# Value rows of 64 middle tokens: summed by TensorE, or scaled by ScalarE and added by GpSimd

**Profile.** One profiled execution on the slowest core, in us unless ns is written; L12 is line 12 of the kernel. 1 busy time (PEld: TensorE's weight loads), 2 busy tenths in 40 slices (PEclk: granted clock), 3 DMA queues, 4 the chain that ended last, 5 costly groups with the idle time before them and its releaser, 6 DMA issues.

```text
span 4145.1 us, 61650 instructions
## 1 busy us (share of the span) xinstructions
PE 4067.2 (98%) x25385; PEld 3641.3 (88%) x25385; DVE 2833.5 (68%) x3874; ACT 1104.0 (27%) x1382; POOL 1398.6 (34%) x1166
## 2 busy tenths in 40 slices
PE   8999999999999999999999999999989999999999
PEld 8999888888999999999999999999967777777777
DVE  5342465442434357798898887888778888888888
ACT  3111352222212121222322222222222222222223
POOL 1112000122000011035577777778034333334320
PEclk9999999999999999999999999999999999999999
DMA  7433228996465545356789999999889999999996
GB/s 205 124 101 104 87 66 210 266 279 212 149 213 193 181 99 112 82 130 131 189 188 281 294 294 287 299 291 293 265 320 353 359 352 356 355 359 349 363 333 233
DMA packets 588394, 969.76 MB, mean 234 GB/s; under 512 B 103618, under 2 KB 399042, under 8 KB 553673
## 3 DMA queue, kind: packets, MB, share of 16 engines
q1 hardware_dynamic: 345344, 415.28, 34.3%
q0 software_dynamic: 134192, 405.57, 30.4%
q10 hardware_dynamic: 108576, 144.97, 12.1%
HBM read 875.20 MB, written 85.95 MB: 232 GB/s over the span
## 4 chain that ended last, share of the span: by engine, by line
PE 89%; DMA 4%; DVE 4%; issue 1%; ACT 1%; SPq 1%; ACTq 0%; DVEq 0%
PE pair L2406 30%; PE pair L2059 28%; PE pair L2464 23%; DMA k_page<-in_cache_k_dram 3%; PE quad L2059 2%; PE quad L2452 1%; DVE h_rows L1937 1%; PE quad L2038 1%; DVE v_lo L1917 1%; PE quad L2380 0%; SPq L593 0%; DMA a_back<-gelu_dram 0%; ACT w_hi L950 0%; DVE kT_page L1577 0%; PE pair L2093 0%
## 5 line engine op out<-in xcount | busy, mean ns | idle before, releaser
L2406 PE MATMUL pair<-act_hi,w_hi 128*128 128x448 f32 x2048 | 749.3, 366 | 0.0
L2406 PE MATMUL pair<-act_hi,w_lo 128*128 128x448 f32 x2048 | 748.6, 366 | 0.0
L2406 PE MATMUL pair<-act_lo,w_hi 128*128 128x448 f32 x2048 | 748.5, 365 | 0.0
L844 POOL DMA_INDIRECT gmat_dram<-g_val,g_idx x384 | 646.5, 1684 | 260.7 <-issue 117.0
L2059 PE MATMUL pair<-act_hi,w_hi 128*128 128x288 f32 x3264 | 717.8, 302 | 13.2 <-ACT tmp L1060 4.8
L2059 PE MATMUL pair<-act_hi,w_lo 128*128 128x288 f32 x3264 | 701.3, 297 | 0.0
L2059 PE MATMUL pair<-act_lo,w_hi 128*128 128x288 f32 x3264 | 699.9, 296 | 0.0
L2464 PE MATMUL pair<-v_hi,wx_hi 128*128 128x512 f32 x1512 | 596.2, 394 | 18.6 <-issue 9.5
L1363 DVE TENSOR_TENSOR w_lo<-w_raw,w_hi 128x2048 fp32r<-128x2048 f32 x102 | 233.2, 2286 | 556.8 <-ACT w_hi L950 556.7
L2464 PE MATMUL pair<-v_hi,wx_lo 128*128 128x512 f32 x1512 | 589.9, 390 | 0.0
L2464 PE MATMUL pair<-v_lo,wx_hi 128*128 128x512 f32 x1512 | 589.1, 390 | 0.0
(11 more groups left out here) (320 smaller groups left out, 5098.1 us busy)
## 6 DMA issues: line engine op xcount, KB each, us to landing
v_raw<-in_peer_v_dram SPq DMA_DIRECT2D x256, 512.0 KB, 7.6
w_raw<-in_peer_u_dram SPq DMA_DIRECT2D x262, 256.0 KB, 6.0
w_raw<-in_peer_u_dram ACTq DMA_DIRECT2D x250, 256.0 KB, 7.5
w_raw<-in_w_in_dram SPq DMA_DIRECT2D x44, 1024.0 KB, 6.5
k_page<-in_cache_k_dram SPq DMA_DIRECT2D x256, 128.0 KB
gelu_dram<-tmp SPq DMA_DIRECT2D x128, 224.0 KB, 12.2
gmat_dram<-zeros SPq DMA_DIRECT2D x48, 512.0 KB, 7.5
a_back<-gelu_dram ACTq DMA_DIRECT2D x128, 192.0 KB, 5.4
```

The source lines that it names most:

```text
L844: pool.indirect_dma_start(out=gmat_cells, out_offset=bass.IndirectOffsetOnAxis(ap=g_idx[:, b, n:n + 1], axis=0), in_=g_val[:, b, n:n + 1], ...
L2406: op = m_(pair[0][:, n % 2, 0:TU], w[n % 2][:, k, :], x[:, k, 0:TU], start=(k == 0 and i == 0), stop=(k == KD - 1 and i == 2))
```

**Old kernel.**

| what | value |
|---|---|
| median of 3 runs | 4151.56 us (4147.97 to 4151.63) |
| profiled execution, time | 4146.85 us |
| profiled execution, span | 4145.1 us |
| TensorE busy, share of the span | 4067.2 us, 98% |
| VectorE busy | 2833.5 us, 68% |
| ScalarE busy | 1104.0 us, 27% |
| GpSimd busy | 1398.6 us, 34% |
| chain that ended last, TensorE's share | 89% |

**Reference program.**

```python
act = jax.nn.gelu(jnp.einsum('nd,nhkd->nhk', h, u[experts]).astype(jnp.float32), approximate=False)
return jnp.einsum('nhk,nhkd->nd', (gate * act).astype(h.dtype), v[experts])
# y = h + that sum; then the last norm: y = rms_norm(y, norm_f_g)
```

**Modification.** The 64 middle tokens get the token on the partition too: partition p below 64 holds slots 0 to 63 of token 384 + p, partition 64 + p its slots 64 to 127. There are 64 steps. In each, GpSimd gathers one row of 2,048 elements for each partition into one of two buffers, ScalarE scales it in place by one weight per partition, and GpSimd adds it to `mid_rows`. `expert_sums`, three transposes of keys on TensorE and their copies are gone; the keys are moved to the other 64 partitions by a DMA. At the end a DMA moves the upper half of `mid_rows` down and VectorE adds it.

```diff
+N_MID = PK // 2
+MID_RING, MID_BATCH = 2, 4
+MID_AT = {S_RING + 9 * m // 5: m for m in range(N_MID)}
+SCALE_AT = {(g, half): [m for m in range(N_MID) if (g, -6 * half) <= (lambda p: (p[0], -6 if p[1] < 6 else 0))(SUMS[9 * m // 5]) <= (g, -6 * half)]
+            for g in range(1, N_VG) for half in range(2)}
...
+            def gather_mid(m):
+                pool.indirect_dma_start(out=m_rows[m % MID_RING][:, :], out_offset=None, in_=v_rows,
+                                        in_offset=bass.IndirectOffsetOnAxis(ap=mid_slot[:, m:m + 1], axis=0)
+                                        ).then_inc(m_in[m % MID_RING], 16)
...
+            def add_mid(m):
+                b = m // MID_BATCH
+                pool.wait_ge(mid_scaled, MID_SCALED + m + 1)
...
+                g.tensor_tensor(mid_rows[:, :], m_rows[m % MID_RING][:, :], mid_rows[:, :], ALU.add).then_inc(mid_done, 1)
+                if m % MID_BATCH == 1 and b + 2 < N_MID // MID_BATCH:
+                    gather_cells(b + 2)
+                pool.wait_ge(mid_done, m + 1)
+                if m + MID_RING < N_MID:
+                    gather_mid(m + MID_RING)
...
             for i in range(S_RING, PK + S_RING):
                 if i < PK:
                     pool.wait_ge(s_done, S_DONE + i - S_RING + 1)
                     gather_slot(i)
-                if i in ROWS_AT:
-                    q, k = ROWS_AT[i]
...
+                if i in MID_AT:
+                    add_mid(MID_AT[i])
+                    if MID_AT[i] == N_MID - 1:
+                        pool.dma_start(m_rows[0][0:NS, :], mid_rows[NS:P, :]).then_inc(mid_in, 16)
...
+            def scale_mid(m):
+                act.wait_ge(mid_wval, m // MID_BATCH + 2)
+                act.wait_ge(m_in[m % MID_RING], M_IN + 16 * (m // MID_RING + 1))
+                a.mul(m_rows[m % MID_RING][:, :], m_rows[m % MID_RING][:, :], mid_w[:, m:m + 1]).then_inc(mid_scaled, 1)
...
-            def expert_sums(q):
-                b, half = divmod(q, 2)
-                pe.wait_ge(e_wval, b * 2 + 2)
-                for j in range(COLS):
-                    pe.wait_ge(e_in[j], 16 * (q + 1) + E_IN)
-                for c in range(2):
-                    for j in range(COLS):
-                        op = m_(pair[2 + half][quadrant(j), c, :], e_w[b % 2][:, j, :],
-                                e_rows[j][:, c * 512:(c + 1) * 512], start=(b == 0), stop=True, skip_group_check=True)
-                op.then_inc(e_mm, 1)
...
                     if d == N_STEP // 2:
                         pe.wait_ge(v_lod, V_AT[ns[-1], 1] + 1)
-                    if (g, d) in SP_STEP:
-                        expert_sums(SP_STEP.index((g, d)))
                     pe.wait_ge(acc_done, g * N_STEP + d - 3)
```

More of the change, by code:

```diff
@@ L61 @@
 N_DENSE = TV // P
-SP_N = 16
 BLOCKS = TV // P
@@ L65 @@
 N_STEP = BLOCKS * D // CUT
-SP_STEP = [divmod(2 * N_STEP + 3 + 21 * q // 2, N_STEP) for q in range(2 * SP_N)]
-SP_LAST = SP_STEP[-1][0]
 V_GROUPS = [(0, 1), (2, 3, 4), (5, 6, 7)] + [tuple(range(n, n + 4)) for n in range(8, N_U, 4)]
@@ L76 @@
 LOW_AT = (0, 1, 3, 4)
-ROWS_AT = {max(i for i, x in enumerate(SUMS) if x < SP_STEP[q]) + S_RING + k: (q + 1, k) for q in range(2 * SP_N - 1) for k in range(3)}
 N_PAIR = N_U // 2
@@ L89 @@
 N_CELL = TU - TV
-assert len(SUMS) == PK and SP_N * 4 == N_CELL
+N_MID = PK // 2
[3 more added lines that the diff above has]
+            for g in range(1, N_VG) for half in range(2)}
+assert sum(len(x) for x in SCALE_AT.values()) == N_MID
+assert len(SUMS) == PK and len(MID_AT) == N_MID and NS == N_CELL == N_MID
 U_RING = 4
@@ L198, in hybrid_step @@
         s_act = r("s_act", [P, PK])
-        e_act = r("e_act", [P, N_CELL])
+        mid_w = r("mid_w", [P, N_MID])
         nf_part = r("nf_part", [P, BLOCKS, D // CUT])
@@ L267, in hybrid_step @@
         r("tmp___", [P, 2, T])
-        iaT = r("iaT", [P, 2 * P])
-        ibT = r("ibT", [P, P])
-        gT = r("gT", [P, P])
+        mid_key = r("mid_key", [P, 3, SLOT_N])
+        mid_col = r("mid_col", [P, 1])
         g_idx = r("g_idx", [P, N_DENSE, SLOT_N], U32)
@@ L309, in hybrid_step @@
         g_back = [None, r("g_back1", [P, 2, TV])]
-        e_w = [r(f"e_w{s}", [P, COLS, QR]) for s in range(2)]
         h_rows = Region(A_MAIN, A_RING)("h_rows", [P, BLOCKS + 1, D])
@@ L313, in hybrid_step @@
         r = Region(A_X, END)
-        mid_rows = Region(A_X, END)("mid_rows", [P, D])
-        e_rows = [r(f"e_rows{s}", [P, D // 2]) for s in range(2)]
+        mid_rows = Region(A_MAIN - D * 4, A_MAIN)("mid_rows", [P, D])
+        m_rows = [r("m_rows0", [P, D])]
         back_at = r.at - BASE
@@ L318, in hybrid_step @@
         g_back[0] = r("g_back0", [P, 2, TV])
-        e_gate = r("e_gate", [P, N_CELL])
-        e_cell = r("e_cell", [P, N_CELL], U32)
-        e_row = r("e_row", [P, 2, N_CELL], U32)
+        mid_gate = r("mid_gate", [P, N_MID])
+        mid_cell = r("mid_cell", [P, N_MID], U32)
+        mid_slot = r("mid_slot", [P, N_MID], U32)
         rows_at = r.at - BASE
-        e_rows += [r(f"e_rows{s}", [P, D // 2]) for s in (2, 3)]
+        m_rows.append(r("m_rows1", [P, D]))
         s_rows = [r(f"s_rows{s}", [P, D]) for s in range(S_RING)]
@@ L359, in hybrid_step @@
         v_rows = peer_v.rearrange("l e d -> (l e) d")
-        v_half_rows = peer_v.rearrange("l e (h d) -> (l e h) d", h=2)
         v_tiles = peer_v.rearrange("l (i j) d -> (l i) j d", j=PK)
@@ L406, in hybrid_step @@
             sem(n) for n in ("sk_tmm", "sk_tev", "q_evd", "sc_mm", "sc_ev", "top_done"))
-        gx_in, gx_exp, sel_done, sel_tmm, sel_tev = (
-            sem(n) for n in ("gx_in", "gx_exp", "sel_done", "sel_tmm", "sel_tev"))
+        gx_in, gx_exp, sel_done, mid_keyed, mid_moved = (
+            sem(n) for n in ("gx_in", "gx_exp", "sel_done", "mid_keyed", "mid_moved"))
         h_turned, h_saved, h_back = sem("h_turned"), [sem(f"h_saved{s}") for s in range(2)], sem("h_back")
@@ L415, in hybrid_step @@
         a_out = [sem(f"a_out{s}") for s in range(2)]
-        e_wval, e_mm, e_added = (sem(n) for n in ("e_wval", "e_mm", "e_added"))
+        mid_wval, mid_done, mid_added = (sem(n) for n in ("mid_wval", "mid_done", "mid_added"))
         ag_in = [sem(f"ag_in{s}") for s in range(2)]
@@ L454, in hybrid_step @@
         dot_done, DOT = x_scaled, 2 * TB
-        e_in, s_in = vp_in, u_row_in[1:1 + S_RING]
+        mid_scaled, MID_SCALED = mid_keyed, 1
+        m_in, mid_in, s_in = vp_in[0:MID_RING], vp_in[MID_RING], u_row_in[1:1 + S_RING]
         PAGE_IN = [0, 16, 16 * 12]
-        E_IN = 16 * DB * PAGES // V_RING
+        M_IN = 16 * DB * PAGES // V_RING
         S_IN = [16 * len(range(j, N_SU, U_RING)) for j in range(1, 1 + S_RING)]
@@ L461, in hybrid_step @@
         CELLS_IN = [16 * (2 + 8 + (8 if s < 2 else 0)) for s in range(4)]
-        def batch_tokens(b):
-            return [SP_N * j + b for j in range(COLS)]
         def value_parts(n):
@@ L492, in piece @@
             return h_rows[:, tb, c * CUT:(c + 1) * CUT]
-        def sum_bank(i):
-            return pair[2 + i][:, :, :].rearrange("p a c -> p (a c)")
         def page_of(n):
@@ L703, in _ @@
             sp.wait_ge(y_scaled, 1)
-            for j in range(COLS):
-                sp.dma_start(y_prompt[0, TV + SP_N * j:TV + SP_N * (j + 1), :], mid_rows[j * QR:j * QR + SP_N, :]).then_inc(y_out, 16)
+            sp.dma_start(y_prompt[0, TV:TU, :], mid_rows[0:NS, :]).then_inc(y_out, 16)
             sp.wait_ge(y_scaled, 2)
@@ L711, in _ @@
                 sp.dma_start(y_prompt[0, tb * P:(tb + 1) * P, D // 2:], h_rows[:, tb, D // 2:]).then_inc(y_out, 16)
-            sp.wait_ge(y_out, 16 * (COLS + 2 + 2 * BLOCKS))
+            sp.wait_ge(y_out, 16 * (1 + 2 + 2 * BLOCKS))
         @block.gpsimd
@@ L863, in gather_cells @@
             def gather_cells(b):
-                for t in batch_tokens(b):
-                    pool.indirect_dma_start(out=e_act[:, t:t + 1], out_offset=None, in_=gelu_cells,
-                                            in_offset=bass.IndirectOffsetOnAxis(ap=e_cell[:, t:t + 1], axis=0)
+                for m in range(MID_BATCH * b, MID_BATCH * (b + 1)):
+                    pool.indirect_dma_start(out=mid_w[:, m:m + 1], out_offset=None, in_=gelu_cells,
+                                            in_offset=bass.IndirectOffsetOnAxis(ap=mid_cell[:, m:m + 1], axis=0)
                                             ).then_inc(back_in[b % 4], 16)
-            def gather_row(q, j):
-                b, half = divmod(q, 2)
[L873 to L876, removed]
+            def gather_mid(m):
+                pool.indirect_dma_start(out=m_rows[m % MID_RING][:, :], out_offset=None, in_=v_rows,
+                                        in_offset=bass.IndirectOffsetOnAxis(ap=mid_slot[:, m:m + 1], axis=0)
+                                        ).then_inc(m_in[m % MID_RING], 16)
             def gather_slot(i):
@@ L884, in weigh @@
             def weigh(b):
[L886 to L892, removed]
```

(68 more changed lines are left out.)

**Estimate beforehand.** TensorE binds the value stage before; after the change VectorE, blocked by GpSimd additions, sets the pace: 244 - 143 = 101 us longer, plus about 10 us for waits, TensorE's saving lost behind it. Forecast 4260 us, range 4185 to 4325.

**Outcome.** The edit cost 4.7% of the run time.

| what | before | after |
|---|---|---|
| median | 4151.6 us (4 runs) | 4352.68 us (4 runs, 4343.73 to 4359.99) |
| ratio | | 1.0471 (95% interval 1.0451 to 1.0491) |
| profiled execution, time and span | 4146.85, 4145.1 us | 4347.12, 4345.3 us |
| TensorE busy, share of the span | 98% | 95% |
| VectorE busy | 2833.5 us | 3064.3 us |

The kernel became 201 us slower.

The account below looks back on a forecast made before the run.

Parts of the forecast that it names:

- The price of one addition: In the value stage each GpSimd addition costs VectorE about 4.5 - 0.7 = 3.8 us, 244 us for all 64.
- The step that failed: In the value stage, VectorE's slack of 143 us is subtracted from the additions' 244 us, leaving 101 us.
- the 10 us that the forecast allowed for waits: In the value stage, about 10 us more for waits that VectorE cannot fill.
- TensorE run four banks ahead of VectorE: In the value stage TensorE may run only four banks ahead, so VectorE then sets the pace, 101 us longer.
- the forecast's sum: In the value stage, blocked VectorE time counts only beyond its slack: 244 - 143 = 101 us longer.
- The forecast's rival: Additions fall into VectorE's waits and bank sums; TensorE's 61.6 us come out whole, 4090 us; chance of faster 0.12.

**Why the forecast had the direction and missed the size.**

The forecast was 4260 us, slower by 108 us, with a range of 4185 to 4325 us; measured were 4352.68 us, slower by 201 us.

The main cause is that the GpSimd additions block VectorE. The forecast read it from a few instructions at the kernel's start (two scalings on VectorE behind a GpSimd subtraction, both with two SBUF inputs), and it is shown: with the additions replaced by GpSimd writes that took 234.5 us but read nothing, the kernel took 4122.64 us, 230 us less than the change. The Trainium skill, SBUF — State Buffer, "Who interferes with whom", states that VectorE with two SBUF inputs contends with a GpSimd instruction that reads SBUF and not with one that only writes it. The trace agrees: `v_lo`, the low part of a value tile that VectorE subtracts from two SBUF inputs, took 1716 ns on average in the kernel with the additions and 1216 ns in the one with the writes.

The price of one addition, forecast at 3.8 us of VectorE and 244 us in all, was nearly right: VectorE's busy time in the value stage rose from 968.35 to 1197.23 us, by 229 us or 3.6 us for each of 64.

The step that failed is the one that took off 143 us because VectorE had that much slack. From TensorE's first value matmul to the end the stage took 1154.5 us before and 1341.9 us after, 187 us more, and of VectorE's idle time in it only 42 us were used up: 186 us before, 145 us after. Against the kernel with the writes, whose idle time was 144 us, none was: with the additions VectorE's busy time is 232 us higher and the stage 233 us longer. The 102 us of assumed slack that were not there, less the 10 us that the forecast allowed for waits and the 15 us by which the price came out lower, are 77 of the 92 us that the forecast is short. Another 13 us lie ahead of the stage, which started at 3003.4 instead of 2990.6 us; why is open, but the first addition starts at 3074.7 us, so the additions are not the reason.

Two things kept the idle time from being used. The forecast let TensorE run four banks ahead of VectorE, but that is not what runs out first: before each half of a group of value tiles TensorE needs the last `v_lo` of that half, and VectorE makes it a step or two ahead. In one case, TensorE ran out of work at 3517.0 us, 0.8 us after that `v_lo` would have ended at its own length (an estimate, from its issue at 3515.00 us and 1.22 us); blocked by an addition, it ended at 3520.0 us. From 3080 to 4200 us TensorE's weight loads waited 170.8 us for `v_lo` in 48 stops, and 5.4 us for a free bank; before the change they waited 10.3 us for `v_lo` in the whole stage. VectorE, in order, then reached the next bank sum and waited for TensorE, 120 us in all (161 us before); this idle time comes after the block and cannot be spent on it.

And the forecast left out TensorE's clock. After a stop from 3517 to 3521 us the granted clock was 0.50, that is 1.2 instead of 2.4 GHz, until about 3526 us; over the stage it was 0.91 against 1.00. The Trainium skill, TensorE: Matmul & The Clock Gate, "HAM oscillation — how this bites in real kernels", describes a kernel in which a wait ahead of each tile lets the clock fall, so that each tile starts slow. The case above shows the same form, 1.00 ahead of the stop and 0.50 after it, though not after every stop: 1.92 us without work near 3542 us left the clock at 1.00. The same 4609 value matmuls kept TensorE busy for 1066.9 us before and 1151.3 us after, 84 us more. Without any matmul running TensorE spent 30 us of the stage before and 191 us after. With 750 unused matmuls put into the waits the clock from 3100 to 3900 us rose from 0.90 to 0.97, and the kernel became 22 us faster, 4330.66 us, although it did more work. So the clock most likely costs those 22 us at least; how much of the 84 us is in the kernel's time is not settled, since the added work has a cost of its own, and the shares of the stops and of the clock were not measured apart.

With half of each addition the kernel took 4179.8 us, 57 us above the run with writes alone. By the forecast's sum it should have cost nothing, since 102 us of blocked time, forecast and measured, lie inside 143 us of slack; 44 us of it were absorbed. With the other half the blocked time rose by 130 us and the stage by 174 us. This isolates the failed step: idle time took in a part of the blocked time at first, and none of it in the end.

The forecast's rival was mispriced too: if VectorE kept up, all of the 61.6 us of removed matmuls were to come out, at 4090 us. With writes in place of the additions the kernel took 4122.64 us, 36 us less than the kernel before timed beside it (4158.64 us). VectorE then waited 31.5 us for `a_back`, the activations that ScalarE fetches behind its scaling, in a stage with a DMA share of 0.97 from 3100 to 3900 us (0.94 before); this transfer took 8.0 us in the median instead of 5.4 us, and whether it was also issued late stays open.

**What to carry to other kernels.**

Before work is moved to GpSimd, count VectorE's instructions with two SBUF inputs in that stage: here each GpSimd addition that read SBUF took 3.6 us from them, its own 4.5 us less what VectorE could do meanwhile. An engine's idle share is not slack until it is shown that the late result is not due at once; here an engine busy for 84% of the stage hid 44 of the first 102 us of blocked time and, against the kernel without such reads, none of all 232 us. Where a late result stops TensorE, look for what the clock loses after the stop: here the same matmuls took 84 us more.

**What the runs showed of the hardware.**

- A GpSimd instruction with two SBUF inputs of 128x2048 took 4.50 us where nothing disturbed it (a subtraction), and an addition of that size 4.93 us on average in the stage; cut into four parts of 128x512 each part took 1.71 us on average, 6.8 us in all (1.25 us at the shortest).
- Two GpSimd memsets of 128x2048, 1.83 us each, left VectorE's two-input instructions at their old length (1216 and 552 ns).
- 750 unused matmuls put into TensorE's waits made the kernel 22 us faster (4352.68 to 4330.66 us), while the granted clock from 3100 to 3900 us rose from 0.90 to 0.97.
